# Fourier mixer: half of the channels' transform, the rest as sums and differences; the order of the work at the head

## What was changed

The channel DFT of a group makes cosine columns 0 to 127, sine columns 0 to 127 and cosine column 128 (258 columns with one of zeros) in place of 512; column 0 of the sine block holds zeros. A pass over the tokens (`along`) works on the cosine half or the sine half alone, and VectorE forms channel f as their sum and channel 256 - f as their difference, from a copy of the cosine part that ScalarE makes (`cosp`). A ninth pass with 4 columns of weights makes channel 128 of the four groups; ScalarE copies it (`f128`), and four small DMAs put its rows into partition 0 of the difference tiles. The rows of the Fourier output weights are permuted to match on the host. Copies of the first 24 channel units are placed between the norm's instructions on ScalarE and VectorE. At the head, tiles 8 to 11 of layer 0's `ada_w` (the gate) are fetched after the first three z tiles and used after z's sixth column tile, and the first norm's sums come after the fourth tile.

```diff
         rt = [place("rt%d" % q, PR0 + 32 * T * 2 + q * T * 4, T, F32) for q in range(2)]
 
         o = PR0
-        Y = place("Y", o, 10 * 2048, BF16, "p (t g c) -> p t g c", t=10, g=4)
+
+        Y = place("Y", o, 10 * 4 * 258, BF16, "p (t g c) -> p t g c", t=10, g=4)
+        cosp = [place("cosp%d" % q, o + 24 * 1024 + q * T * 4, T, F32) for q in range(2)]
+        f128 = place("f128", o + 36 * 1024, T, BF16)
         tf_fno = [place("tff%d" % q, o + 2 * T * 2 + q * T * 4, T, F32) for q in range(2)]
         o += 10 * 2048 * 2
         fT = place("fT", o, 8 * T, BF16, "p (k t) -> p k t", k=8)
...
                     sp.wait_ge(S[n], at(n, i, 4 + l))
                     sp.dma_start(out=dB_s[:, l], in_=dftB_d[l * 128:(l + 1) * 128]).then_inc(S[n], tick(n, i, 8 + l, by=16))
 
+                sp.wait_ge(S["f128"], at("f128", i))
+                for gc in range(4):
+                    sp.wait_ge(S["fTv"], at("fTv", i, gc, 1))
+                    sp.dma_start(out=fT[0:1, 2 * gc + 1, :], in_=f128[gc:gc + 1, :]).then_inc(S["mv_f%d" % gc], tick("mv_f%d" % gc, i, by=16))
+
             states(0)
             dft(1)
             states(1)
...
                 fetch(w_dt[j, 0], 512)
                 z(1)
                 z(2)
+                if i == 0:
+                    for pc in range(8, 12):
+                        ada(0, pc)
                 for g in range(4):
                     for pc in range(2):
                         fetch(w_in[j, 8 + 2 * g + pc])
...
                             ada(0, 12 + q)
                     out(ot)
 
-            for pc in range(12):
+            for pc in range(8):
                 if pc == 2:
 
                     for k in (2, 3):
...
             def linear(acc, wv, col0, kts, ksrc, src, first, last, arrive=None):
 
                 for ki in range(kts):
-                    if arrive is not None:
+                    if arrive is not None and arrive[0] == "fT":
+                        if ki % 2 == 0:
+                            pe.wait_ge(S["fTv"], at("fTv", arrive[1], ki // 2, 0))
+                        else:
+                            pe.wait_ge(S["mv_f%d" % (ki // 2)], at("mv_f%d" % (ki // 2), arrive[1]))
+                    elif arrive is not None:
                         pe.wait_ge(S[arrive[0]], at(*arrive, ksrc + ki))
                     for r0, r1 in RANGES:
                         ins = mm(PA[acc][:, r0:r1], wv[:, ki, col0:col0 + 128], src[:, ksrc + ki, r0:r1],
...
                     ot = pc * 2 + o
                     for k in range(8):
                         ins = mm(ada_bank(i, half)[:, ot * 2:ot * 2 + 2], wv[:, k, o * 128:(o + 1) * 128], scond[:, k, :],
-                                 pq == 0 and o == 0 and k == 0, pq == 11 and o == 1 and k == 7)
+                                 (pq == 0 or i == 0 and pc == 8) and o == 0 and k == 0, pq == 11 and o == 1 and k == 7)
                 ins.then_inc(S["ada_mm"], tick("ada_mm", i, pc))
                 release(n, "ada_mm", i, pc)
 
...
                         if u >= 2:
                             pe.wait_ge(S["Ya" if u % 2 == 0 else "Yv"], at("Ya" if u % 2 == 0 else "Yv", i, u - 2))
                         for kt in range(2):
-                            ins = mm(PM[u % 2][:, 0:512], hT[:, 2 * gc + kt, t * 128:(t + 1) * 128], csd_s[:, kt, :],
+                            ins = mm(PM[u % 2][:, 0:258], hT[:, 2 * gc + kt, t * 128:(t + 1) * 128], csd_s[:, kt, :],
                                      kt == 0, kt == 1)
                         ins.then_inc(S["cdft"], tick("cdft", i, u))
                         u += 1
...
                 pe.wait_ge(S["Yv"], at("Yv", i, 39))
                 for l in range(4):
                     pe.wait_ge(S["ld_dft%d" % l], at("ld_dft%d" % l, i, l + (8 if l < 2 else 4)))
-                for e in range(8):
-                    gc, half = e // 2, e % 2
-                    a = e % 2
-                    f0 = half * 128
-                    if e >= 2:
-                        pe.wait_ge(S["fTa" if a == 0 else "fTv"], at("fTa" if a == 0 else "fTv", i, e - 2))
+                def along(outs, cols, c, name, *event):
+
                     for r in range(2):
                         for lt in range(8):
-                            for c in range(2):
-                                mm(PA[a][:, r * 512:(r + 1) * 512], Y[:, lt, gc, c * 256 + f0:c * 256 + f0 + 128],
-                                   dA_s[:, lt, c, r * 512:(r + 1) * 512], lt == 0 and c == 0, lt == 7 and c == 1)
+                            mm(outs[r], cols(lt), dA_s[:, lt, c, r * 512:(r + 1) * 512], lt == 0, lt == 7)
                     for lt in range(8, 10):
-                        for c in range(2):
-                            ins = mm(PA[a][:, 1024:1280], Y[:, lt, gc, c * 256 + f0:c * 256 + f0 + 128],
-                                     dB_s[:, lt - 8, c, :], lt == 8 and c == 0, lt == 9 and c == 1)
-                    ins.then_inc(S["ldft"], tick("ldft", i, e))
+                        ins = mm(outs[2], cols(lt), dB_s[:, lt - 8, c, :], lt == 8, lt == 9)
+                    ins.then_inc(S[name], tick(name, *event))
+
+
+                along((PM[0][0:4, 0:512], PM[1][0:4, 0:512], PA[1][0:4, 1024:1280]), lambda lt: Y[:, lt, :, 256], 0, "ldft", i, "128")
+                for gc in range(4):
+                    for half in range(2):
+                        if half and gc == 0:
+                            pe.wait_ge(S["f128"], at("f128", i))
+                        elif half:
+                            pe.wait_ge(S["fTv"], at("fTv", i, gc - 1, 1))
+                        elif gc:
+                            pe.wait_ge(S["fTa"], at("fTa", i, gc - 1))
+                        f0 = half * 128
+                        along([PA[half][:, r0:r1] for r0, r1 in RANGES], lambda lt: Y[:, lt, gc, f0:f0 + 128], half,
+                              "ldft", i, gc, half)
                 for pc in range(4):
                     n, wv = weights(8, 256)
                     for oo in range(2):
                         ot = pc * 2 + oo
                         if ot == 0:
-                            pe.wait_ge(S["fTa"], at("fTa", i, 6))
-                        if ot == 1:
-                            pe.wait_ge(S["fTv"], at("fTv", i, 7))
+                            pe.wait_ge(S["fTa"], at("fTa", i, 3))
                         if ot >= 2:
                             pe.wait_ge(S["fta"], at("fta", i, ot - 2))
-                        if ot == 0:
-                            pe.wait_ge(S["fTv"], at("fTv", i, 7))
                         if ot == 7:
                             last_tile(nmlp(i), [wv[:, :, 128:256]], 8, fT, "fo", i, 7)
                             break
-                        linear(ot % 2, wv, oo * 128, 8, 0, fT, True, True).then_inc(S["fo"], tick("fo", i, ot))
+
+                        linear(ot % 2, wv, oo * 128, 8, 0, fT, True, True, ("fT", i) if ot == 0 else None).then_inc(
+                            S["fo"], tick("fo", i, ot))
                         if ot == 5:
                             for k in range(5):
                                 sums(nmlp(i), k, 0)
...
                     mm(outv, ones_b, dAh[:, :, d * 32:(d + 1) * 32], True, False)
                     mm(outv, ones_b, dAl[:, :, d * 32:(d + 1) * 32], False, True).then_inc(S["cum"], tick("cum", j, d, 1))
                 z(5)
+                if i == 0:
+
+                    pe.wait_ge(S["cumv"], at("cumv", j, 1))
+                    for pc in range(8, 12):
+                        ada(0, pc)
 
                 def heads():
 
...
 
             pe.wait_ge(S["ld_cb"], 16)
             pe.wait_ge(S["scond"], 1)
-            for pc in range(12):
+
+            for pc in range(8):
                 ada(0, pc)
-            for r in range(2):
-                for k in range(7):
-                    sums(0, k, r)
-                sums_end(0, r)
+                if pc == 3:
+                    for r in range(2):
+                        for k in range(7):
+                            sums(0, k, r)
+                        if r == 0:
+                            sums_end(0, 0)
+            sums_end(0, 1)
             for i in range(4):
                 (ssd if i % 2 == 0 else fnet)(i)
                 mlp(i)
...
                     act.activation(out=hT[:, k, r0:r1], in_=tf[k][:, 0:r1 - r0], func=AF.Identity,
                                    bias=mb[:, b_off + k, u:u + 1]).then_inc(S["hT"], tick("hT", q, r, k))
 
-            def norm(q, mb, b_off, evict=None):
+            def norm(q, mb, b_off, evict=None, beside=None):
+
 
                 square(q, 7, 0)
                 if evict:
@@ -956,9 +986,16 @@
                 factor(q, 1)
                 square(q, 7, 2)
                 shift(q, mb, b_off, 1, range(4))
+                if beside:
+                    beside(0)
                 factor(q, 2)
                 shift(q, mb, b_off, 1, range(4, 8))
-                shift(q, mb, b_off, 2, range(8))
```

(93 more changed lines are left out.)

## What the kernel has to compute

```python
def ada_modulation(cond, w, b):
    m = jax.nn.silu(cond) @ w + b
    return jnp.split(m[:, None, :], 6, axis=-1)

def fourier_mixer(h, w_out, b_out):
    b, L, D = h.shape
    hg = h.astype(jnp.float32).reshape(b, L, N_FGROUPS, D // N_FGROUPS)   # 4 groups of 256
    f = jnp.fft.fft2(hg, axes=(1, 3), norm="ortho").real
    return f.reshape(b, L, D).astype(h.dtype) @ w_out + b_out
...
    for i in range(DEPTH):                                                # 4
        sm, cm, gm, sf, cf, gf = ada_modulation(c, ada_w[i], ada_b[i])
        h = rmsnorm(x, norm_mix_w[i]) * (1.0 + cm) + sm
        op = ssd_mixer(h, ...) if i % 2 == 0 else fourier_mixer(h, fno_w_out[i // 2], fno_b_out[i // 2])
        x = x + gm * op
        h = rmsnorm(x, norm_mlp_w[i]) * (1.0 + cf) + sf
        x = x + gf * sq_relu_mlp(h, mlp_w1[i], mlp_w2[i])
```

## Baseline

| | us |
|---|---|
| time, median of 3 runs (lowest to highest) | 2853.43 (2850.27 to 2855.34) |
| the profiled execution's own time | 2851.26 |
| its span, slowest core (core 4; all cores 2839.1 to 2849.5) | 2849.5 |
| TensorE busy (share of the span) | 2485.4 (87%) |
| VectorE busy | 1181.1 (41%) |
| ScalarE busy | 1047.2 (37%) |
| GpSimd busy | 409.1 (14%) |

### One profiled run, no edit

One profiled execution on the slowest core, in us unless ns is written; L12 is line 12 of the kernel. 1 busy time (PEld: TensorE's weight loads), 2 busy tenths in 40 slices (PEclk: granted clock), 3 DMA queues, 4 the chain that ended last, 5 costly groups with the idle time before them and its releaser, 6 DMA issues.

```text
span 2849.5 us, 45675 instructions; the slowest of 8 cores (2839.1 to 2849.5 us)
## 1 busy us (share of the span) xinstructions
PE 2485.4 (87%) x16709; PEld 1347.5 (47%) x17006; DVE 1181.1 (41%) x1716; ACT 1047.2 (37%) x1437; POOL 409.1 (14%) x542
## 2 busy tenths in 40 slices
PE   1799888888999979799998897888989997979998
PEld 1455444444555524355554544444445553435554
DVE  0565488742431041432025637886343203133302
ACT  1665565531421041522035655654242104152201
POOL 1001444210011000011100034441001100000000
PEclk9899899999999999999999999999999999989999
DMA  9222411117466430377842223111246653013442
GB/s 196 48 45 49 93 64 57 50 40 120 91 116 117 82 85 8 52 118 115 143 90 44 50 56 79 64 57 35 56 72 118 119 96 100 1 30 60 63 64 90
DMA packets 69046, 215.96 MB, mean 76 GB/s; under 512 B 7776, under 2 KB 10208, under 8 KB 68832
## 3 DMA queue, kind: packets, MB, share of 16 engines
q0 software_dynamic: 42912, 151.28, 32.1%
q1 hardware_dynamic: 25920, 61.74, 6.2%
HBM read 332.78 MB, written 31.46 MB: 128 GB/s over the span
## 4 chain that ended last, share of the span: by engine, by line
PE 74%; DVE 9%; issue 7%; ACT 6%; DMA 3%; another core or an unknown queue 0%; DVEq 0%; ACTq 0%; POOL 0%; SPq 0%; POOLq 0%
PE pa L443 69%; PE pm L443 5%; DVE arena L1232 4%; DVE arena L1229 2%; ACT arena L1165 2%; ACT arena L944 1%; DMA arena<-ada_w 1%; DMA arena<-ssd_w_out 1%; DVE arena L1309 1%; DVE arena L1414 1%; DMA arena<-xT 1%; ACT arena L917 1%; ACT arena L926 1%; DVE arena L1470 0%
## 5 line engine op out<-in xcount | busy, mean ns | idle before, releaser
L443 PE MATMUL pa<-arena 128*128 128x512 bf16 (+4 forms) x14065 | 2297.0, 320 | 170.1 <-DVE arena L1232 91.2
L443 PEld LDWEIGHTS pa<-arena 128*128 128x128 bf16 (+2 forms) x14354 | 1228.8, 100 | 1213.9 <-issue 361.4
L1232 DVE TENSOR_TENSOR arena<-arena 128x512 bf16<-128x512 bf16 (+5 forms) x568 | 415.1, 740 | 516.5 <-ACT arena L973 372.5
L1229 DVE SCALAR_TENSOR_TENSOR arena<-pa,arena 128x1279 f32<-128x1279 f32 (+3 forms) x164 | 203.6, 1256 | 541.8 <-PE pa L443 481.2
L443 PE MATMUL pm<-arena 128*128 128x2 bf16 (+3 forms) x2644 | 246.3, 217 | 183.3 <-DMA arena<-ada_w 42.8
L926 ACT ACTIVATE arena<-arena 128x1280 bf16<-128x1280 f32 (+1 forms) x90 | 94.8, 1053 | 662.5 <-DVE arena L1229 653.3
L973 ACT ACTIVATE arena<-pa 128x1280 f32<-128x1280 f32 x128 | 158.0, 1237 | 394.0 <-PE pa L443 394.0
L1165 ACT ACTIVATE arena<-pa 128x512 bf16<-128x512 f32 x320 | 190.7, 597 | 247.6 <-PE pa L443 178.6
L443 PEld LDWEIGHTS pm<-arena 128*128 128x128 bf16 x2652 | 130.3, 98 | 277.3 <-issue 242.4
L1232 DVE TENSOR_TENSOR arena<-pa,arena 128x512 bf16<-128x512 f32 (+3 forms) x308 | 196.8, 639 | 125.3 <-PE pa L443 124.9
L1229 DVE SCALAR_TENSOR_TENSOR arena<-arena 128x512 f32<-128x512 f32 (+4 forms) x294 | 183.6, 687 | 122.8 <-ACT arena L936 54.0
(11 more groups left out here) (42 smaller groups left out, 328.0 us busy)
## 6 DMA issues: line engine op xcount, KB each, us to landing
arena<-mlp_w POOLq DMA_DIRECT2D x128, 512.0 KB, 7.3
arena<-ada_w POOLq DMA_DIRECT2D x96, 512.0 KB, 5.8
st_out<-arena SPq DMA_DIRECT2D x80, 256.0 KB, 2.1
arena<-ssd_w_in POOLq DMA_DIRECT2D x32, 512.0 KB, 6.2
arena<-xT SPq DMA_DIRECT2D x16, 640.0 KB, 7.1
arena<-ssd_w_out POOLq DMA_DIRECT2D x16, 512.0 KB, 11.7
arena<-dftA SPq DMA_DIRECT2D x16, 512.0 KB, 9.4
x_spill<-arena SPq DMA_DIRECT2D x8, 640.0 KB, 9.0
```

Source lines behind the costliest of these rows:

```text
L443: return pe.matmul(out, lhsT, rhs, start=start, stop=stop, skip_group_check=True)
L1229: return dve.scalar_tensor_tensor(out=out, in0=in0, scalar=scalar, in1=in1, op0=op0, op1=op1)
L1232: return dve.tensor_tensor(out=out, in0=in0, in1=in1, op=op)
```

## Forecast, written ahead of the run

The head and the two Fourier stages decide, with TensorE bounding the token transform: 17 us at the head plus 2 x 39 (13 channel, 26 token per layer) make 95 us, to 2758 us, between 2742 and 2780.

## Timing with the edit

The kernel now needs 2.9% less time.

The changed kernel takes 2772.95 us (median of 4 runs, 2770.6 to 2970.77) against 2852.05 us for the kernel before (now 4 runs, 2850.27 to 2855.34); the ratio is 0.9712, 95% interval 0.9687 to 0.9737.

What follows compares the result with a forecast made beforehand.

Steps and rivals of the forecast that it cites:

- the eight passes of the token transform: Token transform: TensorE bounds it; each pass halves from 7.4 to 3.7 us, some 62 us becomes about 36, 26 per layer.
- VectorE's sum and difference: Token transform: VectorE's two combinations, estimated at 3 us, fit under the next cosine pass.
- The head's forecast: Head of the program: scaling starts near 53.5 instead of 71.48, about 18 us earlier; counted as 17 us.
- the channel transform: Layer's first Fourier stage: shorter copies turn 31 us into 20, starting beside the norm hides about 2; 13 us per layer.
- a pair should take about 1.0 us: Channel transform: a pair of copies falls from 1.53 us to about 1.0 with 258 columns for 512; 31 becomes 20.
- starting beside the norm hides about 2 more: Channel transform: copies that start beside the norm hide about 2 us more per layer.
- The forecast's case for a slower kernel: Half clock over nine passes (67 us against 62), copies stretching the norm, postponed tiles stalling projections: about 2862 us; chance 0.02.
- the postponed tiles: Head: four tiles land during z and use a TensorE gap before the next stage; in the slower case they stall projections.

## Afterwards

### Why the direction was right and the time 15 us too short

The kernel became 79 us faster (2852.05 to 2772.95 us) mainly because the eight passes of the token transform have half the matmuls, and TensorE bounds them. The stage from the first matmul of the token transform up to the projection's first copy went from 65.5 to 40.9 us, means of eight cores and two layers, 49.4 us for both layers. With each pass run two times the gain of that part vanished: the kernel took 2829.9 us, about 60 us more by the ratios to the kernel before. VectorE's sum and difference, 1.49 and 1.48 us, fit under the next cosine pass of 3.7 us, as the forecast had it.

The head's forecast, 17 us, was right. The first scaling had waited for twelve modulation tiles and the sums behind them; with eight tiles and the sums behind the fourth it moved from 71.48 to 52.73 us on the slowest core, and layer 1's Fourier stage began 17.6 us earlier on the mean of the cores. On the way there the addition of the bias, which ends the wait for the tiles, came 13.1 us earlier on the mean of the cores, and the wait for the sums behind it fell by 5.5 us on the slowest core. Putting the head back in the old order cost 18 us by the ratios. From the first scaling to layer 1 the changed kernel takes 940.1 us on the mean of the cores, 940.3 with the head put back and 939.1 before the change, so that the four tiles used later gave nothing of weight back.

The step that failed was the channel transform, the stage with the norm in it: "a pair should take about 1.0 us" (two units of matmuls, one copied out by ScalarE and one by VectorE, twenty such pairs) and "starting beside the norm hides about 2 more", 13 us a layer. It brought 6.7 us a layer (43.9 to 37.2 us). Two terms were mis-sized.

The larger one is the pair, and behind it the clock. A pair is VectorE's copy and its wait for TensorE, 0.69 + 0.84 us before the change. The forecast's reason names only the copy: with 0.48 us for it, and the wait as it was, a pair comes to 1.32 us. To reach 1.0 us the wait had to fall by some 0.3 us as well, which the forecast took without saying so, and matmuls of half the columns shorten it only if the clock stays. It did not stay. With 258 columns for 512 the clock granted to TensorE over this stage was 0.54 and 0.58 of full speed in the two layers instead of 0.88, that is 1.2 GHz and not 2.4 most of the time. Four matmuls of 258 columns then took 1.02 us, as long as four of 512 had; VectorE's copy fell to 0.43 us, its wait stayed at 0.84, and a pair took 1.27 us. With matmuls of 512 columns put back, and the short copies kept, the clock returned to 0.87 and a pair in a row took the same 1.27 us. With extra matmuls that nothing reads between the units the clock was 1.00, the wait 0.64 and the pair 1.06 us, almost the forecast's figure; the stage fell to 33.6 us on average. The low clock also reached into the token transform, whose first pass, one of four columns of weights, began at 1.2 GHz: that stage took 40.3 to 41.7 us, and 38.9 to 39.5 us with the extra matmuls. Together the clock explains about 5.4 of the missing us in each layer. The Trainium skill, in "TensorE: Matmul & The Clock Gate", Part 1, gives N / 1.2 GHz from one matmul to the next while the array is cold and N / 2.4 GHz plus 2.5 ns once it is warm, 426.7 and 215.7 ns at 512 columns. The trace agrees: the weight loads of that first pass, each followed by a 512-column matmul, stood 0.43 us apart until the clock rose, and behind that six of them took 1.21 us.

```profile
1034.30 0.13 PEld L454 LDWEIGHTS pm<-arena 128*4 128x4 bf16 x1 [0.30 <-issue]
1034.72 0.13 PEld L454 LDWEIGHTS pm<-arena 128*4 128x4 bf16 x1 [0.30 <-issue]
1035.15 0.13 PEld L454 LDWEIGHTS pm<-arena 128*4 128x4 bf16 x1 [0.30 <-issue]
...
1037.28 1.21 PEld L454 LDWEIGHTS pm<-arena 128*4 128x4 bf16 x6 [0.30 <-issue]
```

The lines are the changed kernel's timeline in layer 1 (start, us, engine, operation, idle before).

The smaller one is the placement. With all copies behind the norm the stage averaged 37.2 us, as it does with 24 of the 40 units beside it; where the clock stayed low in both, the placement saved about 0.3 us a layer, where 2 had been counted. ScalarE and VectorE carry the norm themselves (without copies in it, ScalarE was busy for 11.04 of its 11.93 us), and they take their instructions in the program's order: between two of the norm's instructions a copy waits for TensorE as long as it does behind the norm, and nothing is scaled meanwhile. Here VectorE scales again only after the last of four such copies:

```profile
1006.09 0.43 DVE L1368 CAST arena<-pm 128x258 bf16<-128x258 f32 x1 [0.84 <-PE pm L454]
...
1006.43 2.73 DVE L1276 SCALAR_TENSOR_TENSOR arena<-arena 128x512 f32<-128x512 f32 x4
```

The sum of the parts agrees with the whole: 17.6 at the head, 13.5 in the two channel stages and 49.4 in the two token transforms make 80.5 us of the 81.7 us by which the mean span of the cores fell. The forecast's case for a slower kernel had the low clock in it, but expected it through all nine passes, together with stalls at the projections; the clock came back in the first pass, and the postponed tiles stalled nothing that lasted.

### What to carry to other kernels

Where TensorE waits for copies of its results, half the columns need not mean half the time: look at the granted clock of that stage before the change, and work the sum out at the lower level too, since a stage that gets lighter may lose the higher one. Split a pair into its copy and its wait, and give a reason for each part that is to shrink. Work moved beside a stage hides only if its engines have idle time there and can use it in the order of the program; ScalarE and VectorE were the norm's own engines. What TensorE does without a pause can be counted in matmuls, and there the forecast held.

### What the hardware showed that was not expected

TensorE can stay at 1.2 GHz for some 25 us while it works most of the time. In the kernel with all copies behind the norm, nineteen pairs ran in one row behind it on core 4, at 1.27 us a pair; TensorE was busy for 20.12 of 25.30 us and the granted clock was 0.50 throughout (stretch and length in us, busy time and number of TensorE's matmuls, of its weight loads, of VectorE, ScalarE and GpSimd, then the clock, DMA share and GB/s):

```profile
1007.00:1032.30 25.30, 20.12 (x76) 5.78 (x77) 8.11 (x19) 7.58 (x20) 0.00 (x0) 0.50 0.32 97
```

With matmuls of 512 columns and copies of 258, pairs in a row took the same 1.27 us at the higher clock (0.87 over the stage). More matmuls made the stage faster: with the extra ones that nothing reads, 155 matmul records in place of the changed kernel's 89, core 4's stage in layer 1 took 33.3 us in place of 36.95. The same row of 258 columns ran at either level: on two of the eight cores the clock rose within it, and why it did there and not on the others stays open.
